# A two-layer diffusion backbone on one core: condition rows first, weight halves behind the last residual, reciprocals by thirds

## What was changed

The condition rows are loaded ahead of the first modulation weights. DVE's ten modulation columns are cut 4, 3, 3 instead of 7, 3, and the last three are loaded behind the first input weights; Silu runs after square 1 instead of square 3. In the output projection the weight halves no longer all stand between residuals 22 and 23: ACT makes three high halves after square 6, two ahead of the root and two behind it; DVE makes three low halves after the last residual and four after the reciprocal. The reciprocal, the spreading product and the copy run by thirds of the columns.

```diff
-ADA_CUTS = (0, 7, 10)
+ADA_CUTS = (0, 4, 7, 10)
...
+        COLUMNS = [slice(j * P, (j + 1) * P) for j in range(NB)]
...
                     sp.dma_start(vecs[:, :], vec[bass.ds(l, 1)].rearrange("a p n -> (a p) n")).then_inc(vec_in.sem, 16)
+                    sp.dma_start(crow[:, :, :], crow_d).then_inc(crow_in.sem, 16)
                     for p in range(2):
                         part = slice(ADA_CUTS[p], ADA_CUTS[p + 1])
                         sp.dma_start(wada_v[:, part], wada_b[:, part]).then_inc(ada1_vin[p].sem, 16)
                         if p == 0:
-                            sp.dma_start(crow[:, :, :], crow_d).then_inc(crow_in.sem, 16)
                             sp.dma_start(wada_p[:, :, :, :], wada_a[:, 0:ADA_PE]).then_inc(ada1_in.sem, 16)
...
                 sp.wait_ge(const_in.sem, 48)
+                if l == 0:
+                    part = slice(ADA_CUTS[2], ADA_CUTS[3])
+                    sp.dma_start(wada_v[:, part], wada_b[:, part]).then_inc(const_in.sem, 16)
...
                 def rows(which):
-                    pe.wait_ge(rs_inv.sem, rs_inv.at(l, which + 1))
-                    for b in range(NB):
-                        mm = MM(ps[:, b, 0:BLK], ones[32 * b:32 * b + 1, :], normed[32 * b:32 * b + 1, 2, :], start=True, stop=True)
-                    mm.then_inc(rs_row.sem, 1)
+                    for j in range(NB):
+                        pe.wait_ge(rs_inv.sem, rs_inv.at(l, NB * which + j + 1))
+                        if j == 2:
+                            pe.wait_ge(rs_rows.sem, rs_rows.at(l, NB * which + 1))
+                        for b in range(NB):
+                            mm = MM(ps[:, j % 2 * NB + b, 0:P], ones[32 * b:32 * b + 1, :], normed[32 * b:32 * b + 1, 2, COLUMNS[j]], start=True, stop=True)
+                        mm.then_inc(rs_row.sem, 1)
...
                 def big_rows(which):
-                    act.wait_ge(rs_row.sem, rs_row.at(l, which + 1))
-                    for b in range(NB):
-                        A(inv_rows[:, b * BLK:(b + 1) * BLK], ps[:, b, 0:BLK], ACT.Copy).then_inc(rs_rows.sem, 1)
+                    for j in range(NB):
+                        act.wait_ge(rs_row.sem, rs_row.at(l, NB * which + j + 1))
+                        A(inv_rows[:, :].rearrange("p (b n) -> p b n", n=BLK)[:, :, COLUMNS[j]], ps[:, j % 2 * NB:j % 2 * NB + NB, 0:P], ACT.Copy).then_inc(rs_rows.sem, 1)
...
                     square(0, c)
-                    if c == 3 and l == 0:
+                    if c == 1 and l == 0:
                         act.wait_ge(crow_in.sem, crow_in.at(l, 16))
...
                             act.wait_ge(adao_used.sem, LATE)
-                        for i in order_of(0):
+                    square(1, n - 16)
+                    if n == 22:
+                        for i in order_of(0)[0:3]:
                             weight_high(0, i)
-                    square(1, n - 16)
 
                 act.wait_ge(w_used.sem, w_used.at(l, 24))
-
-
+                for i in order_of(0)[3:5]:
+                    weight_high(0, i)
                 big_root(1)
+                for i in order_of(0)[5:7]:
+                    weight_high(0, i)
                 big_rows(1)
...
                     dve.wait_ge(rs_root.sem, rs_root.at(l, which + 1))
-                    V.reciprocal(normed[:, 2, :], normed[:, 1, :]).then_inc(rs_inv.sem, 1)
+                    for j in range(NB):
+                        V.reciprocal(normed[:, 2, COLUMNS[j]], normed[:, 1, COLUMNS[j]]).then_inc(rs_inv.sem, 1)
...
                         first_modulation(0)
+                        first_modulation(1)
                     statistics(0)
                     if l == 0:
+                        first_modulation(2)
                         dve.wait_ge(ada1_used.sem, ada1_used.at(l, 1))
-                        first_modulation(1)
...
                     if n == 22:
                         weight_sums(0, 0)
                         weight_sums(0, 1)
-                        for i in order_of(0):
-                            weight_low(0, i)
+                for i in order_of(0)[0:3]:
+                    weight_low(0, i)
                 dve.wait_ge(z_free_d.sem, z_free_d.at(l, 10))
                 statistics(1)
+                for i in order_of(0)[3:7]:
+                    weight_low(0, i)
                 dve.wait_ge(rs_rows.sem, rs_rows.at(l, 2 * NB))
                 dve.wait_ge(spilled.sem, spilled.at(l, 32 + 16 * KC))
```

More of the change, by code:

```diff
@@ L525, in build @@
         rs_root = sig("rs_root", 2)
-        rs_inv = sig("rs_inv", 2)
-        rs_row = sig("rs_row", 2)
+        rs_inv = sig("rs_inv", 2 * NB)
+        rs_row = sig("rs_row", 2 * NB)
         rs_rows = sig("rs_rows", 2 * NB)
@@ L2085, in first_modulation @@
                 def first_modulation(part):
-                    dve.wait_ge(ada1_vin[part].sem, ada1_vin[part].at(l, 16))
+                    if part < 2:
+                        dve.wait_ge(ada1_vin[part].sem, ada1_vin[part].at(l, 16))
+                    else:
+                        dve.wait_ge(const_in.sem, 64)
                     for j in range(ADA_CUTS[part], ADA_CUTS[part + 1]):
@@ L2130, in normalised @@
                         ins.then_inc(nh_ok.sem, 1)
+                    dve.wait_ge(rs_rows.sem, rs_rows.at(l, NB))
                     for b in range(NB):
-                        dve.wait_ge(rs_rows.sem, rs_rows.at(l, b + 1))
                         for s, part in FIRST[b]:
```

## The computation

```python
def rmsnorm(x, g):
    x32 = x.astype(jnp.float32)
    y = x32 * lax.rsqrt(jnp.mean(x32 * x32, axis=-1, keepdims=True) + EPS)
    return (y * g.astype(jnp.float32)).astype(x.dtype)

def trunk_layer(x, cond, p, ctx):
    sh1, sc1, g1, sh2, sc2, g2 = jnp.split(jax.nn.silu(cond) @ p['w_ada'] + p['b_ada'], 6, axis=-1)
    h = rmsnorm(x, p['norm1_g']) * (1 + sc1) + sh1
    q_m, k_m, v_m, o_m, gate_m, conv_in, cq_raw, ckv_raw, krope = split_in(h @ p['w_in'])
    ...
    mix = jnp.concatenate([y_m, y_c, y_a.reshape(B, T, MLA_W)], axis=-1) @ p['w_out']
    x = x + g1 * mix
    h2 = rmsnorm(x, p['norm2_g']) * (1 + sc2) + sh2
    gu = h2 @ p['ffn_w_gu']
    x = x + g2 * ((jax.nn.silu(gu[..., :D_FF]) * gu[..., D_FF:]) @ p['ffn_w_down'])
    return x, (ckv, krope, st_f, st_b)
```

## Where the time went without the edit

| What | Value |
|---|---|
| time, median of 3 runs | 3325.09 us |
| the profiled execution, its time and its span | 3318.58 us, 3316.8 us |
| busy share of the span: PE, DVE, ACT, POOL | 94%, 65%, 36%, 20% |
| chain that ended last: PE, DVE, ACT, issue, DMA | 72%, 14%, 5%, 4%, 3% |
| PE clock granted, 35 to 53 us and 884 to 898 us | 0.58 and 0.50 of full speed |
| spacing of DVE's modulation dot products at the start | 1.21 us (29.21 to 30.42) |
| reciprocal of 96x384, each of 4 | 2549 ns |

### Profiler output for the unedited kernel

One profiled execution on the slowest core, in us unless ns is written; L12 is line 12 of the kernel. 1 busy time (PEld: TensorE's weight loads), 2 busy tenths in 40 slices (PEclk: granted clock), 3 DMA queues, 4 the chain that ended last, 5 costly groups with the idle time before them and its releaser, 6 DMA issues.

```text
span 3316.8 us, 49012 instructions
## 1 busy us (share of the span) xinstructions
PE 3130.9 (94%) x19954; PEld 2830.8 (85%) x19954; DVE 2140.4 (65%) x3443; ACT 1203.1 (36%) x1985; POOL 653.9 (20%) x450
## 2 busy tenths in 40 slices
PE   5999999999789999999989998999997999999998
PEld 4998766668689999999979986666696999999998
DVE  5894745555878878878766847455416544454986
ACT  3222445553342232233342324455525323223332
POOL 0001232212012222231010103222220222231400
PEclk7997989999889999999999979999998999999999
DMA  6210000005424444476221100000220222224752
GB/s 270 93 39 6 13 5 5 3 21 198 140 79 139 124 131 137 123 272 200 63 112 42 31 1 14 5 3 3 83 74 34 73 80 80 62 78 144 247 167 78
DMA packets 109153, 287.96 MB, mean 87 GB/s; under 512 B 10560, under 2 KB 14080, under 8 KB 104576
## 3 DMA queue, kind: packets, MB, share of 16 engines
q1 hardware_dynamic: 108928, 284.82, 26.0%
HBM read 234.81 MB, written 49.98 MB: 86 GB/s over the span
## 4 chain that ended last, share of the span: by engine, by line
PE 72%; DVE 14%; ACT 5%; issue 4%; DMA 3%; SPq 1%; POOL 1%; DVEq 0%; ACTq 0%; POOLq 0%
PE ps L1493 29%; PE ps L1015 12%; PE ps L1406 7%; PE ps L1522 4%; DVE dots_o L2604 2%; PE ps L1371 2%; PE ps L1240 2%; PE ps L1393 2%; PE ps L1392 2%; PE ps L1394 2%; DVE wr L2768 2%; DVE gd L2770 1%; PE ps L1182 1%; DVE pmx L2494 1%; PE ps L1142 1%
## 5 line engine op out<-in xcount | busy, mean ns | idle before, releaser
L1493 PE MATMUL ps<-t_low,wr 128*128 128x288 f32 x4224 | 581.3, 299 | 21.6 <-ACT diag L1960 10.6
L1493 PEld LDWEIGHTS ps<-t_low,wr 128*128 128x128 f32 x4224 | 575.6, 192 | 22.8 <-issue 17.6
L1522 PE MATMUL ps<-gd,wr 128*128 128x288 f32 x3696 | 503.4, 299 | 22.4 <-DVE z L2814 21.6
L1522 PEld LDWEIGHTS ps<-gd,wr 128*128 128x128 f32 x3696 | 501.0, 191 | 24.6 <-issue 13.5
L1493 PE MATMUL ps<-t_up,wr 128*128 128x288 f32 x3168 | 440.4, 300 | 19.2 <-DVE t_up L2632 10.8
L1493 PEld LDWEIGHTS ps<-t_up,wr 128*128 128x128 f32 x3168 | 433.1, 192 | 24.0 <-issue 15.8
L1015 PE MATMUL ps<-a_hi,w_halves 128*128 128x384 f32 x1992 | 411.7, 337 | 13.7 <-DVE a_lo L2149 5.0
L1015 PEld LDWEIGHTS ps<-a_hi,w_halves 128*128 128x128 f32 x1992 | 349.3, 188 | 24.1 <-issue 7.5
L2494 DVE TENSOR_REDUCE pmx<-ps 128x1 f32<-128x384 f32 (+1 forms) x400 | 213.5, 542 | 175.4 <-PE ps L1371 171.6
L1406 PE MATMUL ps<-pt,va 128*128 128x512 f32 (+1 forms) x608 | 302.1, 579 | 0.0
L1823 ACT ACTIVATE pt<-ps 128x512 f32<-128x512 f32 (+1 forms) x304 | 175.7, 579 | 254.3 <-PE ps L1394 252.0
(11 more groups left out here) (336 smaller groups left out, 4744.9 us busy)
## 6 DMA issues: line engine op xcount, KB each, us to landing
acts<-z SPq DMA_DIRECT2D x44, 576.0 KB, 7.2
f_raw<-wgu SPq DMA_DIRECT2D x24, 1024.0 KB, 6.2
wada_f<-wada_c SPq DMA_DIRECT2D x96, 256.0 KB, 2.7
f_raw<-wdn SPq DMA_DIRECT2D x88, 256.0 KB, 3.1
z<-wgu SPq DMA_DIRECT2D x20, 1024.0 KB, 6.5
gd_raw<-acts SPq DMA_DIRECT2D x66, 288.0 KB, 3.5
w_raw<-win SPq DMA_DIRECT2D x32, 512.0 KB, 3.6
wada_o<-wada_b SPq DMA_DIRECT2D x24, 512.0 KB, 4.4
```

Source lines behind the costliest of these rows:

```text
L1493: mm = MM(ps[:, bank + j, 0:QC], wr[:, w_slot(f, i), w, ks], t[:, a, k, j * QC:(j + 1) * QC], start=(first and k == 0 and n == 0), stop=(k ...
L1522: mm = MM(ps[:, D_BANK[2 * o + e], 0:QC], wr[:, d_slot(st), w, os_], gd[:, st % DR, a, e * QC:(e + 1) * QC], start=(fresh and f == 0 and v ...
```

## Measured

New time over old: 1.0023, so close to no change.

Ten runs of each kernel gave a median of 3329.08 us after the change (3323.44 to 3334.32) against 3320.53 us before (3317.82 to 3326.13). The ratio is 1.0023 with a 95% interval of 1.0015 to 1.0031: slower by about 8 us. The profiled execution of the changed kernel took 3326.24 us, span 3324.5 us, against a span of 3316.8 us before.

A forecast was written before the change was run, and what follows sets the result against it. The prediction took the kernel as bound by TensorE nearly everywhere. Start -7.4 and switches +3.4 and +8.3 us sum to +4.3, with some 0.5 us of small losses: 3330 us, range 3322 to 3336.

The forecast's parts named there:

- The loss at the switch: Output projection to FFN: scaling starts near 898.1 and 2534.9, waiting for stores behind the load; 3.4 and 8.3 us lost.
- the time that load and stores take together: Second FFN weights' load plus last two residual stores, before DVE's scaling: about 8.8 us; 11 in both layers means about 3334.
- the 4.7 us forecast: Switch of layer 0: statistics come 4.7 us sooner; in layer 1 no sooner, DVE being idle there anyway.
- The gain at the start: Kernel start: condition rows second in the queue, earlier Silu, first normalisation at about 55.7 instead of 63.09, 7.4 us gained.
- DVE's last dot products: Kernel start: DVE takes the last three modulation weights until 53, then two weight remainders before the first normalisation.
- Reciprocals by thirds: Switch to FFN: computing reciprocals by thirds gives about 1 us more.
- The sum: Whole kernel: -7.4 + 3.4 + 8.3 = +4.3 us, with some 0.5 us of small losses, 3330 us.
- some small losses: Whole kernel: some 0.5 us added to the +4.3 us sum.
- The likeliest case: Whole kernel: within 0.2% of the time before, on the slow side, likeliest 3330 us; chance 0.55.
- the other outcome: Switch to FFN: stores do not end last, both ends gain, time near 3313 us; chance of faster 0.12.

## Afterwards

### Why the prediction held, and where its terms were off

**The main cause.** The changed kernel is slower because DVE's scaling at the head of the FFN waits for stores of the residual that were pushed back without their code being touched. The DMA program waits for all seven low halves, loads the second FFN weights, and only then issues the last two stores. The change moved four low halves behind the reciprocals, so load and stores moved with them. With the two stores put ahead of that wait and nothing else altered, the changed kernel fell from 3329.08 to 3307.08 us, below the 3320.5 to 3321.6 us of the kernel before; the same reordering in the kernel before changed nothing that could be measured (ratio 0.9999, interval 0.9989 to 1.0009).

**The loss at the switch: right in kind, a little small.** The prediction put it at 3.4 us in layer 0 and 8.3 us in layer 1. Measured from the start of a residual just ahead of it (residual 22 in layer 0, 23 in layer 1) to the first scaling, the switch grew by 3.7 us (19.75 to 23.49) and 8.8 us (10.45 to 19.29). The term that was under-sized is the time that load and stores take together, put at 8.8 us from the trace before; from the issue of the load to the scaling it took 9.4 us in layer 0 (887.87 to 897.27) and 9.6 us in layer 1 (2527.07 to 2536.71). Before the change the end of the stores was hidden, so it could only be bounded by the short transfer queued behind them:

```profile
885.67 0.71 SPq L864 DMA_DIRECT2D vecs<-vec  x1
```

That transfer landed 8.0 us later, at 893.67, which is 9.9 us after the issue of the load at 883.73. The prediction took 1.1 us less, and no row shows that deduction; the measured 9.4 and 9.6 us lie between the two. With the switch changed and the old start kept, the kernel took 13.6 us more than before (interval 9 to 18), which is the sum of both layers and about 1 us. Which share belongs to the later issue and which to the 1 MB load ahead was not run apart: in layer 1 the stores were issued 8.3 us after the last residual was ready (2519.1 to 2527.44), and the load in front of them took 6.8 us to land there, 6.5 us in layer 0. The load took 5.0 us when no store was queued behind it, so these times are not the load's alone.

The Trainium skill, page "DMA: Bandwidth & Descriptors", section "Queues, rings and completion order", says that each DMA engine consumes descriptors in ring order, and also that a later one may finish its write before an earlier one. In the changed kernel's layer 0 the trace agrees with the order as far as landings show it: the load, issued at 887.87, landed at 894.4; the two stores, issued from 888.25, released the scaling at 897.27; the short transfer issued behind them at 889.19 landed at 897.6. The Trainium skill's page "DMA: Bandwidth & Descriptors", section "Anatomy of one DMA — SWDGE (gpsimd) path", says that a semaphore wait happens on the issuing sequencer before dispatch, in a section on transfers issued by GpSimd, where this kernel's are issued by SyncE. The trace agrees: the two stores stood behind such a wait although their data had been ready for 8.3 us.

**Why layer 1 lost more.** In layer 0 DVE was the late engine before the change: with seven low halves ahead of it, residual 23 began at 883.62. Taking them out let it begin at 878.23, which is 4.2 us won there (residual 22 was already 1.18 us sooner), near the 4.7 us forecast; the stores then took back more. In layer 1 DVE had waited for TensorE before residual 23 (4.96 us idle there before the change), so there was nothing to win, and the whole delay of the stores showed.

**The gain at the start: right within the noise, with one wait left out.** It was forecast at 7.4 us, from Silu at about 20.7, TensorE's modulation from about 31.4 and the first normalisation at about 55.7. The trace has 20.71, 31.32 and 56.65. In that execution 6.4 us were won. The prediction let DVE's last dot products end the start, near 53; they did end at 52.5, but TensorE's 96 modulation products took 19.24 us where 18.07 had been carried over, the reciprocal rows and ACT's high halves of the input weights came behind them, and DVE waited 1.52 us for these halves. The same start code in the execution with the stores ahead of the load had the products done in 16.40 us (granted clock 0.80 instead of 0.64 of full speed from 30 to 40 us), DVE did not wait, and the first normalisation began at 55.09. With the start changed alone it began at 55.05, 8.0 us sooner. Timed over ten runs, the new start alone is worth 6.4 us by the medians, 7.3 us by the ratio (interval 4.3 to 10.3), so the forecast of 7.4 us stands within the noise.

**Reciprocals by thirds: a gain that does not show.** In the switch of layer 0 the time from the first reciprocal to the last copied row fell from 5.65 us (889.02 to 894.67) to 3.7 us (882.92 to 886.60), where the forecast was about 1 us; but the stores ended last. With the stores out of the way the switch took 13.98 us instead of 19.75 in layer 0, and 9.54 instead of 10.45 in layer 1: that is what moving the weight halves and cutting the reciprocals were worth together, 6.7 us; no run parts the two.

**The sum.** Forecast were +4.3 us and some small losses, 3330 us; the median is 3329.08 and the ratio 1.0023. Measured against 3320.53 us of the same set, the rise is 8.5 us (5 to 10 by the interval), not 5. That the absolute time was hit is partly luck: the three runs known beforehand lay high (3325.09). The likeliest case, a rise within 0.2%, is just missed at 0.23%, though the interval (0.15% to 0.31%) reaches below that line. The two traces do not add up from these places alone: -6.4 at the start, +3.7 and +8.8 at the switches and +4.7 in the recurrence (last section) make +10.8, the spans differ by 7.7, and the 3.1 us that came back elsewhere, most of them after the switches, were not followed up. The prediction also named the other outcome, that the stores do not end last and the time is near 3313 us; with the stores put ahead the kernel shows it, at 3307 us.

### What to carry to other kernels

When work is moved later on one engine, look for every semaphore count that this work feeds, and for what stands behind that wait in another engine's program order: here two stores that needed none of it. A wait that is hidden in the profile before has no row of its own there; its issue time, what queues ahead of it and who needs it must be put together by hand. Issue transfers whose data are ready before those whose waits may slip: that order made no measurable difference in the old kernel and was worth 22 us in the new one.

### What the runs showed of the hardware that was not expected

Between the same two DMA issues (the load of the cached context, at 251.44 us in the kernel before, and the store of the new cache, at 361.46) the profiled execution of the kernel before took 110.0 us and that of the changed kernel 114.7 us, so the traces seem to say that the new start loses 4.7 of its 6.4 us. The stretches of that time (the changed kernel reaches this work 6.4 us sooner, so that its rows are further on in it), for the kernel before, the changed kernel, and the kernel before with only the stores reordered (each row: stretch in us, its length, busy time and count of PE, PEld, DVE, ACT and POOL, granted clock as a share of full speed, DMA share, GB/s):

```profile
260.00:270.00 10.00, 8.85 (x82) 7.91 (x80) 1.99 (x3) 7.21 (x15) 0.66 (x2) 1.00 0.00 0
270.00:280.00 10.00, 10.00 (x67) 9.21 (x68) 2.67 (x10) 2.33 (x5) 2.28 (x1) 0.67 0.01 2
280.00:290.00 10.00, 10.00 (x48) 9.22 (x47) 3.94 (x13) 1.28 (x4) 0.61 (x1) 0.50 0.00 0
290.00:300.00 10.00, 10.00 (x56) 8.12 (x58) 4.29 (x12) 1.60 (x6) 0.61 (x1) 0.63 0.00 0
```

```profile
260.00:270.00 10.00, 9.90 (x61) 9.39 (x61) 2.81 (x7) 2.51 (x6) 2.94 (x2) 0.58 0.00 0
270.00:280.00 10.00, 10.00 (x54) 8.98 (x54) 1.87 (x7) 2.33 (x5) 0.61 (x1) 0.50 0.01 2
280.00:290.00 10.00, 10.00 (x48) 9.33 (x48) 3.22 (x12) 1.28 (x4) 0.00 (x0) 0.50 0.00 0
290.00:300.00 10.00, 10.00 (x66) 8.03 (x67) 4.86 (x13) 1.60 (x6) 1.20 (x2) 0.71 0.01 2
```

```profile
260.00:270.00 10.00, 8.86 (x70) 7.86 (x67) 1.38 (x2) 7.22 (x15) 0.00 (x0) 0.86 0.00 0
270.00:280.00 10.00, 10.00 (x49) 9.78 (x49) 3.28 (x10) 2.19 (x5) 2.93 (x2) 0.50 0.00 0
...
290.00:300.00 10.00, 10.00 (x53) 8.98 (x53) 1.69 (x6) 0.73 (x3) 0.61 (x1) 0.50 0.00 0
```

The granted clock falls from full (2.4 GHz) to half (1.2 GHz) in a part of the recurrence where TensorE pauses now and then (busy 8.85 of 10 us in the first row), and in the profiled execution of the kernel before it fell later in that work than in any other. The kernel with only the stores reordered has the old start, reaches the first of the two issues 0.2 us apart from the kernel before, and takes 114.7 us as well (251.63 to 366.33); so do the other three kernels, between 114.7 and 114.8 us. The 4.7 us are therefore no effect of the new start: one trace of six had a shorter half-speed stretch. In the repeated times the new start alone is worth 6.4 us by the medians (interval of the ratio 4.3 to 10.3), where a loss of 4.7 of its 8.0 us would have left 3.3. A difference of 5 us between two single profiles of this kernel can therefore come from the clock alone, and needs the repeated times to be believed. What sets the moment of the fall was not tried.
